# An encoder layer: the mixer's output projection as seven quarter products, with the sums for it on VectorE

## The diff under test

- The output projection is made by seven quarter products on the banks 4 to 6, without units of its own. Their inputs: `mixed[t][h]`, tile t of the tokens, h = 0 the mLSTM half of the inner dimension, h = 1 the attention half; `wo_quarter[h][i]`, i the half of the columns.
- VectorE makes wo_t1 and wo_t3 behind the softmax, ahead of the `hmT` copies; wo_t1 lies in `lnp`. It makes the other sums between the products and adds each product to the residual as it comes. Statistics are taken by halves.
- `cq_t1` and `cq_t3` move from behind `pv` to behind both `normalise` calls, ahead of `take_transposed`.
- GpSimd's value sums start at `wo_sums` 3 instead of `mixer_done`; the sums themselves are as before.
- ScalarE issues the load of `lnp` behind wo product 4 instead of in the front.
- The loads that reuse the slots of wo0 and wo1 (co1 and the first expert chunk) both wait for wo product 7, instead of each for its own unit.

```
+        wo_s1, wo_s2, wo_s3, wo_s4 = (S10[:, half + 512 * i:half + 512 * i + 512].rearrange("p (k t) -> p k t", k=KT // 2) for i in range(4))
+        wo_t1 = lnp.rearrange("p (k n) -> p k n", k=KT // 2)
+        mixed = [[tT[:, 4 - 4 * h:8 - 4 * h, t * P:t * P + P] for h in range(2)] for t in range(TT)]
+        wo_quarter = [[ring[:, s * SLOT + half - half * h:s * SLOT + SLOT - half * h].rearrange("p (k n) -> p k n", k=KT // 2)
+                       for s in (front_slot("wo0")[0], front_slot("wo1")[0])] for h in range(2)]
+        wo_t2, wo_t3, wo_t4 = wo_quarter[0][0], wo_quarter[0][1], wo_quarter[1][0]
...
-        UNITS = ["akav", "mq", "mk", "mo", "mv", "aq", "ck0", "ck1", "cvA", "hmT", "pv", "wo0", "wo1",
+        UNITS = ["akav", "mq", "mk", "mo", "mv", "aq", "ck0", "ck1", "cvA", "hmT", "pv",
...
+            elif piece in ("wo0", "wo1"):
+                eng.wait_ge(wo_product, 7)
...
-            pool.wait_ge(mixer_done, 1)
+            pool.wait_ge(wo_sums, 3)
...
-            project("wo0", tT, order=(4, 5, 6, 7, 0, 1, 2, 3), late="pv")
-            project("wo1", tT)
+            landed("wo0")
+            landed("wo1")
+            X, Y, Z = psum[4], psum[5], psum[6]
+            quarter_product(X, mixed[0][0], wo_quarter[0][0]).then_inc(wo_product, 1)
+            wait_taken(pe, "pv")
+            quarter_product(Y, mixed[0][1], wo_quarter[1][0]).then_inc(wo_product, 1)
+            pe.wait_ge(wo_sums, 1)
+            quarter_product(Z, wo_s1, wo_t1).then_inc(wo_product, 1)
+            pe.wait_ge(wo_sums, 2)
+            pe.wait_ge(wo_added, 1)
+            quarter_product(X, wo_s2, wo_t2, fresh=False).then_inc(wo_product, 1)
+            pe.wait_ge(wo_sums, 3)
+            pe.wait_ge(wo_added, 3)
+            quarter_product(Z, wo_s4, wo_quarter[1][1], fresh=False).then_inc(wo_product, 1)
+            pe.wait_ge(wo_added, 4)
+            quarter_product(X, wo_s3, wo_t3, fresh=False).then_inc(wo_product, 1)
+            pe.wait_ge(wo_sums, 4)
+            quarter_product(Y, mixed[1][1], wo_t4).then_inc(wo_product, 1)
...
-            act_e.dma_start(lnp, ln_p[0:1].to_broadcast([P, 2 * D])).then_inc(ln_landed[0], 16)
...
+            act_e.wait_ge(wo_product, 4)
+            act_e.dma_start(lnp, ln_p[0:1].to_broadcast([P, 2 * D])).then_inc(ln_landed[0], 16)
             rstd(0, 0)
             rstd(0, 1)
...
+            for piece in ("wo0", "wo1"):
+                s, n = front_slot(piece)
+                dve.wait_ge(slot_landed[s], 16 * n)
+            link(v.tensor_tensor(wo_t1, wo_quarter[0][1], wo_quarter[0][0], ALU.subtract))
+            v.tensor_tensor(wo_t3, wo_quarter[1][1], wo_quarter[0][1], ALU.subtract)
             wait_unit(dve, "hmT")
             for i in range(2):
                 v.tensor_copy(tT[:, 4 + 2 * i:6 + 2 * i, :], unit_banks("hmT")[i][:].rearrange("p (m t) -> p m t", m=2)).then_inc(taken["hmT"], 1)
-
-            wait_unit(dve, "pv")
-            v.memset(nwt[:, 15:16], 0.0).then_inc(mixer_done, 1)
-            for piece in ("cq0", "cq1"):
-                s, n = front_slot(piece)
-                dve.wait_ge(slot_landed[s], 16 * n)
-            link(v.tensor_tensor(cq_t1, cq_quarter[0][1], cq_quarter[0][0], ALU.subtract))
-            v.tensor_tensor(cq_t3, cq_quarter[1][1], cq_quarter[0][1], ALU.subtract)
...
+            def half_statistics(t, i):
+                return v.bn_stats(lst[:, t, i, :], res[:, t, 512 * i:512 * i + 512])
+
+            X, Y, Z = psum[4], psum[5], psum[6]
             dve.wait_ge(x_landed, 16)
-            for i, u in enumerate(("wo0", "wo1")):
-                wait_unit(dve, u)
-                for t in range(TT):
-                    add_to_residual(t, i, unit_banks(u)[t]).then_inc(taken[u], 1)
-            wait_taken(dve, "wo0")
-            wait_taken(dve, "wo1")
-            for t in range(TT):
-                statistics(t)
+            wait_taken(dve, "hmT")
+            wait_taken(dve, "pv")
+            v.tensor_tensor(wo_s1, mixed[1][0], mixed[1][1], ALU.add).then_inc(wo_sums, 1)
+            dve.wait_ge(wo_sums, 1)
+            v.tensor_tensor(wo_s2, wo_s1, mixed[0][0], ALU.subtract)
+            dve.wait_ge(wo_product, 1)
+            add_to_residual(0, 0, X).then_inc(wo_added, 1)
+            v.tensor_tensor(wo_t2, wo_quarter[1][1], wo_t1, ALU.subtract).then_inc(wo_sums, 1)
+            dve.wait_ge(wo_sums, 2)
+            v.tensor_tensor(wo_s4, mixed[0][1], wo_s2, ALU.subtract)
+            v.tensor_tensor(wo_s3, mixed[0][0], mixed[1][0], ALU.subtract).then_inc(wo_sums, 1)
+            dve.wait_ge(wo_product, 2)
+            dve.wait_ge(wo_added, 1)
+            add_product(0, 0, Y).then_inc(wo_added, 1)
+            v.tensor_tensor(wo_t4, wo_quarter[1][0], wo_t2, ALU.subtract).then_inc(wo_sums, 1)
+            dve.wait_ge(wo_product, 3)
+            add_to_residual(1, 1, Z).then_inc(wo_added, 1)
+            dve.wait_ge(wo_product, 4)
+            add_to_residual(0, 1, X).then_inc(wo_added, 1)
+            dve.wait_ge(wo_added, 4)
+            half_statistics(0, 0)
+            dve.wait_ge(wo_product, 5)
+            add_product(0, 1, Z).then_inc(wo_added, 1)
+            dve.wait_ge(wo_added, 5)
+            link(half_statistics(0, 1))
+            v.bn_aggr(lag[:, 0, :], lst[:, 0].rearrange("p c s -> p (c s)")).then_inc(var_ready, 1)
+            dve.wait_ge(wo_product, 6)
+            add_product(1, 1, X).then_inc(wo_added, 1)
+            add_to_residual(1, 0, X).then_inc(wo_added, 1)
+            dve.wait_ge(wo_added, 7)
+            half_statistics(1, 1)
+            dve.wait_ge(wo_product, 7)
+            add_product(1, 0, Y).then_inc(wo_added, 1)
+            dve.wait_ge(wo_added, 8)
+            link(half_statistics(1, 0))
+            v.bn_aggr(lag[:, 1, :], lst[:, 1].rearrange("p c s -> p (c s)")).then_inc(var_ready, 1)
             for t in range(TT):
                 normalise(t, 0, normed)
+            for piece in ("cq0", "cq1"):
+                s, n = front_slot(piece)
+                dve.wait_ge(slot_landed[s], 16 * n)
+            link(v.tensor_tensor(cq_t1, cq_quarter[0][1], cq_quarter[0][0], ALU.subtract))
+            v.tensor_tensor(cq_t3, cq_quarter[1][1], cq_quarter[0][1], ALU.subtract)
             take_transposed("x1T0", 0)
             take_transposed("x1T1", 1)
```

More of the change, by code:

```diff
@@ L271, in layer_program @@
         cq_product, cq_sums, cq_copied, cq_added = sem("cq_product"), sem("cq_sums"), sem("cq_copied"), sem("cq_added")
-        mixer_done, sums_ready, values_ready = sem("mixer_done"), sem("sums_ready"), sem("values_ready")
+        sums_ready, values_ready = sem("sums_ready"), sem("values_ready")
+        wo_product, wo_sums, wo_added = sem("wo_product"), sem("wo_sums"), sem("wo_added")
         x_landed, memT_landed = sem("x_landed"), sem("memT_landed")
@@ L613, in project_T, with project @@
                 return ins
-            def project(u, lhs, order=range(KT), late=None, between=None):
+            def project(u, lhs, between=None):
                 banks = open_unit(u)
@@ L620, in project @@
                 for t in range(TT):
-                    for n, k in enumerate(order):
-                        if between and t == 1 and n == 5:
+                    for k in range(KT):
+                        if between and t == 1 and k == 5:
                             between()
-                        if late and t == 0 and n == KT // 2:
-                            wait_taken(pe, late)
-                        ins = mm(banks[t][:], lhs[:, k, t * P:(t + 1) * P], w[:, k, :], start=n == 0, stop=n == KT - 1)
+                        ins = mm(banks[t][:], lhs[:, k, t * P:(t + 1) * P], w[:, k, :], start=k == 0, stop=k == KT - 1)
                 close_unit(u, ins)
@@ L703, in _, with quarter_product @@
             project_T("ck1", memT_sb)
-            def quarter_product(bank, rows, cols):
+            def quarter_product(bank, rows, cols, fresh=True):
                 for k in range(KT // 2):
-                    ins = mm(bank[:], rows[:, k, :], cols[:, k, :], start=k == 0, stop=k == KT // 2 - 1)
+                    ins = mm(bank[:], rows[:, k, :], cols[:, k, :], start=fresh and k == 0, stop=k == KT // 2 - 1, skip_group_check=True)
                 return ins
@@ L1603, in add_to_residual, with take_transposed @@
                 return v.scalar_tensor_tensor(out=res[:, t, c], in0=res[:, t, c], scalar=DEEPNORM_ALPHA, in1=bank[:], op0=ALU.mult, op1=ALU.add)
+            def take_transposed(u, t):
+                wait_unit(dve, u)
+                v.tensor_copy(tT[:, 0:4, t * P:(t + 1) * P], unit_banks(u)[0][:].rearrange("p (k t) -> p k t", k=4)).then_inc(taken[u], 1)
             def add_product(t, i, bank):
@@ L1607, in add_product @@
                 return v.tensor_tensor(res[:, t, c], res[:, t, c], bank[:], ALU.add)
-            def take_transposed(u, t):
-                wait_unit(dve, u)
```

(10 more changed lines are left out.)

## The computation

```
mix = concat(sliding_window_attention(x), mlstm(x)) @ w_out      # 256x1024 @ 1024x1024
h1  = layer_norm(alpha * x  + mix)
ca  = softmax((h1 @ w_cq) (mem @ w_ck)^T / 16) (mem @ w_cv) @ w_co   # 4 heads, 256 memory tokens
h2  = layer_norm(alpha * h1 + ca)
ff  = sum over the top 4 of 32 experts of gate * swiglu(h2 @ w_gu[e] + b_gu[e]) @ w_down[e] + b_down[e]
out = layer_norm(alpha * h2 + ff)
```

## Baseline

| | |
|---|---|
| median of 3 runs | 1156.79 us (1156.68 to 1158.17) |
| profiled execution | 1157.45 us, span 1155.5 us |
| busy: PE, DVE, ACT, POOL | 1062.2, 392.2, 168.4, 64.8 us |
| chain that ended last | PE 70%, DMA 23%, DVE 3% |
| mean granted TensorE clock | 0.968 of full speed |
| HBM read | 443.84 MB, 385 GB/s over the span |

### Its profile

One profiled execution on the slowest core, in us unless ns is written; L12 is line 12 of the kernel. 1 busy time (PEld: TensorE's weight loads), 2 busy tenths in 40 slices (PEclk: granted clock), 3 DMA queues, 4 the chain that ended last, 5 costly groups with the idle time before them and its releaser, 6 DMA issues.

```text
span 1155.5 us, 20100 instructions
## 1 busy us (share of the span) xinstructions
PE 1062.2 (92%) x8027; PEld 466.1 (40%) x8029; DVE 392.2 (34%) x1243; ACT 168.4 (15%) x380; POOL 64.8 (6%) x40
## 2 busy tenths in 40 slices
PE   9999999998999669999966769999979989998997
PEld 8668649753333223333321213333323333333333
DVE  0715546574333113333311113333313313332323
ACT  1123211221111001111100001111111111111112
POOL 0511452000000000000000000000000000000000
PEclk9999999999999989999997789999999999999999
DMA  9984245979999999999999999999999999999995
GB/s 337 362 293 146 73 146 219 385 305 400 429 435 430 430 433 433 432 430 431 432 433 431 432 431 432 432 432 432 430 433 432 431 428 433 433 425 429 434 423 245
DMA packets 36671, 445.34 MB, mean 385 GB/s; under 512 B 3936, under 2 KB 5216, under 8 KB 21696
## 3 DMA queue, kind: packets, MB, share of 16 engines
q1 hardware_dynamic: 33888, 439.85, 90.5%
q10 hardware_dynamic: 2752, 5.04, 1.4%
HBM read 443.84 MB, written 1.05 MB: 385 GB/s over the span
## 4 chain that ended last, share of the span: by engine, by line
PE 70%; DMA 23%; DVE 3%; another core or an unknown queue 2%; ACT 1%; issue 1%; SPq 0%; DVEq 0%
PE bank L945 23%; PE bank L970 13%; DMA ring<-in_w_down 11%; DMA ring<-in_w_gu 11%; PE bank L921 6%; PE bank L609 6%; PE bank L626 5%; PE bank L908 3%; PE bank L765 2%; PE bank L707 2%; PE bank L914 2%; PE bank L828 1%; PE bank L952 1%; PE bank L958 1%; DMA ring<-in_w_mq 1%
## 5 line engine op out<-in xcount | busy, mean ns | idle before, releaser
L945 PE MATMUL bank<-ring,wk 128*32 128x512 f32 x3072 | 367.0, 628 | 66.7 <-DMA ring<-in_w_gu 66.7
L945 PEld LDWEIGHTS bank<-ring,wk 128*32 128x32 f32 x3072 | 103.2, 115 | 302.2 <-issue 265.5
L970 PE MATMUL bank<-ring,wk 128*32 128x512 f32 x1632 | 205.1, 600 | 9.1 <-DMA ring<-in_w_down 9.1
L1883 DVE TENSOR_SCALAR wk<-bank 128x256 f32<-128x256 f32 x51 | 21.6, 424 | 536.7 <-PE bank L945 536.7
L921 PE MATMUL bank<-wk 64*128 64x512 f32 x416 | 103.3, 615 | 2.9 <-ACT wk L1351 2.9
L970 PEld LDWEIGHTS bank<-ring,wk 128*32 128x32 f32 x1632 | 63.4, 110 | 78.1 <-issue 49.6
L1337 ACT ACTIVATE wk<-wk 128x256 f32<-128x256 f32 x51 | 21.2, 416 | 452.7 <-DVE wk L1883 452.7
L609 PE MATMUL bank<-ring 128*128 128x256 f32 x320 | 70.4, 380 | 0.5 <-DMA ring<-in_w_mq 0.5
L921 PEld LDWEIGHTS bank<-wk 64*128 64x128 f32 x416 | 35.8, 186 | 71.8 <-issue 65.3
L609 PEld LDWEIGHTS bank<-ring 128*128 128x128 f32 x320 | 60.3, 190 | 8.8 <-issue 0.8
L908 PE MATMUL bank<-res,wk 128*32 128x256 f32 x832 | 56.5, 389 | 0.1
(11 more groups left out here) (345 smaller groups left out, 869.2 us busy)
## 6 DMA issues: line engine op xcount, KB each, us to landing
ring<-in_w_gu SPq DMA_DIRECT2D x55, 4096.0 KB, 34.8
ring<-in_w_down SPq DMA_DIRECT2D x27, 4096.0 KB, 38.3
ring<-in_w_gu SPq DMA_DIRECT2D x18, 2048.0 KB, 14.4
ring<-in_w_down SPq DMA_DIRECT2D x9, 2048.0 KB, 11.8
ring<-in_w_in SPq DMA_DIRECT2D x4, 2048.0 KB, 26.3
ring<-in_w_ck SPq DMA_DIRECT2D x2, 2048.0 KB, 25.0
ring<-in_w_cv SPq DMA_DIRECT2D x2, 2048.0 KB, 13.6
ring<-in_w_out SPq DMA_DIRECT2D x2, 2048.0 KB, 16.7
```

Source lines behind the costliest of these rows:

```text
L945: ins = mm(hidden(bank, g), rows[:, kk, c, :], half_columns(w[:, kk, :], g), start=False, stop=2 * c + kk == KT - 1, skip_group_check=True)
L970: ins = mm(strip(7, 2 * d + b), actT[:, b, 2 * c + gg, :], wd[:, gg, b, 512 * d:512 * d + 512], start=c == 0 and gg == 0 and b == 1, stop= ...
```

## A guess before measuring

TensorE's chain of waits up to the query products was taken as the bound. -3.6 (product gone) + 5.7 (wait for copy) + 2.3 (clock) = +4.4 us gave 1161.2; forecast range 1159.2 to 1163.5, 8-in-10 range 1156.2 to 1164.6.

## Measured

Run time stayed within half a per cent, up by 0.37%.

The changed kernel took 1161.28 us (median of 16 runs, 1159.54 to 1166.19), the kernel before 1157.17 (16 runs on the same chip, 1156.25 to 1160.5). The ratio is 1.0037, interval 1.0028 to 1.0046: **slower, by 4.3 us (3.2 to 5.3)**. 1161.2 was forecast.

What follows compares the result with a forecast made beforehand.

Steps and rivals of the forecast that it cites:

- The bound: TensorE's chain of waits up to the query products: a shift of their start reaches the end one to one.
- One product removed: Output projection: seven quarter products instead of eight let the query products start 3.6 us early if nothing waits.
- the wait of 5.7: Ahead of the query products: TensorE, done with the transposes at 174.1, idles 5.7 us for Vector's copy of x1T0.
- The front and the inside of the projection: wo_t1 and wo_t3 behind the softmax cost nothing, with 1.1 us of cover; no wait inside the seven products.
- Half statistics as free: Vector's half statistics, reading one SBUF tile, run beside GpSimd sums at no cost; otherwise normalise 0 begins at about 164.
- The port: GpSimd sums and Vector's two-SBUF-input sums exclude each other, even long ones of 4.5 us, and linked waiters alternate.
- the first rival: Faster: Vector is not held behind long GpSimd sums, TensorE never idles, the 3.6 us stay: 1153.2 us; chance 0.14.
- The start: The first query product starts at 179.8 instead of 177.7, +2.1 us, behind cq_t1, cq_t3 and the copy of x1T0.
- the near tie: At 170.2 GpSimd and Vector ask within 0.1 us; given to GpSimd; if Vector wins, the start is at 178.7.
- The clock: After the idle gap TensorE's clock falls to 0.50 in the query products: +2.3 us, bounds 0 and 3.2.
- Rival 2: No change: mild alternation, start at 177.7 to 178.7, clock falls late or costs least: 0 to +2.3, about 1158; chance 0.22.
- Rival 3: Slower still: wo products stall on t4 (2.9 us) or value sums come late: +6 to +9, about 1164.5; chance 0.09.

Runs made afterwards that it cites:

- e4: The kernel before, with only cq_t1 and cq_t3 moved behind the two normalise calls: 1156.6 us, 0.9996 of the kernel before.
- e2: The changed kernel with six extra constant matmuls into a free bank ahead of the wait for x1T0: 1158.77 us, 1.0013 of the kernel before.
- e1: The changed kernel with Vector's copies of x1T0 and x1T1 ahead of cq_t1, and cq_t3 behind cq_t2: 1153.82 us, 0.9966 of the kernel before.
- e3: The changed kernel with GpSimd's six sums of value products cut to one column: 1155.31 us, 0.9982 of the kernel before.
- again_3: The changed kernel unaltered, run once more: 1160.19 us.

## Afterwards

### Why the prediction came true, step by step

**The bound: right.** A shift of the query products reaches the end one to one, as the line above shows in both directions.

**One product removed: right.** The block of products is shorter by 3.44 us (44.74 to 41.30 between its start and the transposes). The 3.6 of the forecast are 0.2 too many, but the wait of 5.7 was counted from the same 174.1, so this falls out of the sum.

**The front and the inside of the projection: right.** The 96 records have no gap, so wo_t2, wo_t4 and the half normalisation come in time; wo_t4 (L1653) ended at 143.24, less 0.8 the forecast's 142.4. The front cost nothing that shows: the projection starts at 129.66 to 131.79 us in the eight traces that have wo_t1 and wo_t3 there, at 130.99 and 130.46 in before and e4, so the 0.8 of after is scatter. The moved load of the LayerNorm row cost nothing: the copy of x1T0 is the only thing that TensorE waited for between 130 and 266 us.

**Half statistics as free: right.** L1635 at 149.98 took 0.69 us while GpSimd's L557 ran from 149.04 to 153.56. The Trainium skill says in "SBUF — State Buffer", section "Who interferes with whom", that a Vector instruction with at most one input in SBUF, outside its two-port modes, does not contend with GpSimd; the 0.69 agrees.

**The port: right in kind, and shown now for long sums.** A one-column sum of Vector lasted 4.35 us and ended with a long sum of GpSimd (L561), which no row of before showed; this was the point on which the first rival, at 1153.2, hung. The rule of the Trainium skill that the prediction cites ("SBUF — State Buffer", section "SBUF: two separate sides"), that the pair is held for a whole instruction, agrees with the 4.35 us. The events that I forecast for normalise 0 and 1 (159.8, 165.4, 167.1, 169.4) came at 160.59, 166.17, 167.89 and 170.10, so within 0.1 us once 0.8 is taken off.

**The start: the term of +2.1 us was too large; +1.1 was measured.** The step that came out the other way is the near tie that I gave to GpSimd: "gets in to 171.5; the second pass ends at 172.6". Vector's L1619 started at 170.97 and GpSimd's L568 was asked for at 171.09, so Vector got in and one alternation fell out. The prediction named that case, with the start at 178.7; the 179.54 of after less 0.8 are 178.74. All four traces of the changed kernel have it, so it is no chance of one execution; the rows of before put the two within 0.1 us and could not decide it.

**The clock: +2.3 us forecast; 1.9 on the mean of four traces in the query products, 2.8 (some 1.6 either way) by e2.** The restarts of the expert loop were a fair stand-in.

**What the sum lacked.** The gap ahead of the query products is 1.1 + 1.9 = 3.0 us by the traces, the ratio says 4.3 (3.2 to 5.3). With the measured terms the forecast would have been 1161.2 - 4.4 + 3.0 = 1159.8, inside its range, but 1.5 short of the measured median. So the mechanism was right, and that 1161.2 came within 0.1 us is luck: one term was too large by 1.0, and a rest of about 1.3 us (0.2 to 2.3 by the interval) has no step in the prediction. The rest is not located. The cold routing, which adds a mean of 1.0 over the four traces, is not its cause as far as these show, since the next stage gives most of it back. The trace of after, the longest of its 16 runs, cannot stand for the median either. The expert stage in single traces (897.1 to 899.3) is not separable from its own scatter, which e1 and e4 show with full clock in all the stages before it (897.2 and 898.9). The times of before scatter as well, from 1155.83 to 1161.14 in the 30 runs beside e1. What sets off the cold routing is open.

**The rivals.** Rival 1 fell with L1564. Its gain was still there to be had, at nearly its time (1153.82 against 1153.2), but through the order of Vector's work and not through the port. Rival 2, no change, had the start right (177.7 to 178.7, measured 178.74), and the near tie on which it hung went its way; but the clock did not cost its least, and the interval of 3.2 to 5.3 lies above its +0 to +2.3. Rival 3's stall in the projection did not come.

### What to carry to other kernels

Work that is moved off an idle stretch of an engine must not land ahead of the one instruction for which the critical engine waits: the same two sums cost 4.5 us of the start in front of the copy, and nothing behind it. Shortening the critical engine's own work also takes away the cover of what ran beside it, so the edit that was free in the longer kernel (e4) has to be costed again in the shorter one. And where GpSimd's sums and Vector's two-input sums meet, lay their rows side by side and play out who asks first, because here each held the other off for a whole instruction.

### What the runs showed of the hardware that was not expected

- A Vector sum with two inputs in SBUF can last as long as GpSimd's sum beside it, however short it is itself: one column took 4.35 us (L1564) instead of 0.16, and a one-column sum of GpSimd 2.12 us (L569 in e3) instead of 0.19.
- Vector also got in between two GpSimd sums that stand back to back with no wait between them: L561 lasted 5.50 us instead of 4.5 because L1616 ran until 160.59.
- The clock stayed at 1.00 behind gaps of 1.31 and 1.41 us and fell behind those of 4.42 to 4.45 us, where the fall cost 1.5 to 2.8 us in the same 224 records. The length of a gap alone does not say which it will be: at a later wait (L958 in before and e4, L981 or L983 in the others) the clock fell behind gaps of 3.00 to 3.16 us in six traces and stayed at 1.00 behind 3.14 (e2) and 3.16 us (again_3).
- In after the routing of the experts ran at 0.54 and 0.50 from 254 to 262 us although the rows show TensorE busy all the time, and at 1.00 in other executions of the same program. The 3.55 us that it lost were 0.73 us some 50 us later, since TensorE waited less at its next wait and kept its clock there.
